# Norm gains on the turned rows, a pool stage without folds, and two more slots in an eight-core decoder trunk

## The diff under test

The gains are read as 24 rows of 128, turned once by TensorE in the attention stage, and kept as one column per channel (GAINS). The FFN input is turned without gains and multiplied by them on the way out of PSUM (HTF). The pool input takes no gain before the window product; its gain is multiplied after it. The pooling table is scaled by ScalarE's and VectorE's own operand, without PTF. The window and group products use three passes into 64 rows instead of stacked ones with a fold. The mean square is summed through the bias of the logarithm. Between the steps of the pool stage one item is split at a time. The RAW ring's extra slots go from 12 to 14, the WH ring's from 2 to 3; of the row loads SCALE (64 rows) stays.

```diff
-RAW_SLOTS, RAW_EXTRA, W_SLOTS, W_EXTRA = 16, 12, 5, 2
+RAW_SLOTS, RAW_EXTRA, W_SLOTS, W_EXTRA = 16, 14, 5, 3
...
@@ sync
+            for j, row in enumerate((0, 1, 3)):
+                sp.dma_start(GROWS[j * KT:(j + 1) * KT, :], rows_in[row, 0, :].rearrange("(k p) -> k p", p=P)).then_inc(gains_loaded, 16)
...
-                    sp.dma_start(GAIN0[:], rows_in[0]).then_inc(gain0_loaded, 16)
-                elif i == ROWS_AFTER:
-                    sp.wait_ge(xg_done, 2)
-                    for j, row in enumerate((GAIN_MIX1, SCALE, GAIN_FFN1)):
-                        sp.dma_start(row[:], rows_in[1 + j]).then_inc(rows_loaded, 16)
+                elif i == SCALE_AFTER:
+                    sp.dma_start(SCALE[:], rows_in[2, 0:MAIN, :]).then_inc(scale_loaded, 16)
@@ scalar
+                nc.scalar.activation(GAINS[:].rearrange("p j k -> p (j k)"), bank(0)[:, P:P + 3 * KT], ACT.Copy).then_inc(gains_ready, 1)
...
             def inverse_rms(norm, rows=OWN):
+                act.wait_ge(sq_done, 2 * norm + 2)
                 act.wait_ge(ssum_done, norm + 1)
-                nc.scalar.activation(RT[0:rows, norm:norm + 1], SSUM[0:rows, norm:norm + 1], ACT.Ln, bias=EPSC[0:rows, :],
-                                     scale=1.0 / D).then_inc(rt_ln, 1)
+                nc.scalar.activation(RT[0:rows, norm:norm + 1], SS[0:rows, 2 * norm + 1:2 * norm + 2], ACT.Ln,
+                                     bias=SSUM[0:rows, norm:norm + 1], scale=1.0 / D).then_inc(rt_ln, 1)
...
             def ffn(layer, rows):
+                if layer:
+                    refill("pool", 1, lag=2)
                 for n in range(2):
                     square_half(norm, n, rows)
                     turned_hi(layer, n, rows)
+                inverse_rms(norm, rows)
                 if layer:
                     refill("gu", layer, 0, 0)
-                inverse_rms(norm, rows)
...
             inverse_rms(N_POOL)
-            act.wait_ge(pt_scaled, 1)
-            nc.scalar.activation(PTT[:, :, 0:MAIN], PTF[:], ACT.Copy).then_inc(pt_hi, 1)
+            nc.scalar.activation(PTT[:, :, 0:MAIN], TABLE[:], ACT.Copy, scale=RT[:, N_POOL:N_POOL + 1]).then_inc(pt_hi, 1)
+            pool_input_hi(1)
             for n in range(2):
+                hi(split[0])
                 act.wait_ge(pf_done, n + 1)
                 nc.scalar.activation(PP[:, 4 * n:4 * n + 4, 0:MAIN], PF[:, 4 * n:4 * n + 4, :], ACT.Copy).then_inc(pp_hi, 1)
-            for n in range(2):
-                refill("pool", n, lag=2)
-            for n in range(2):
-                low(FOLD_POOL + n, GU[n], "pool", n)
@@ vector
+            def first_mean_square(norm, rows=OWN):
+                dve.wait_ge(sq_done, 2 * norm + 1)
+                nc.vector.tensor_scalar(SSUM[0:rows, norm:norm + 1], SS[0:rows, 2 * norm:2 * norm + 1], 1.0 / D, EPS,
+                                        ALU.mult, ALU.add).then_inc(ssum_done, 1)
...
+            def gained(layer, n, rows):
+                dve.wait_ge(turn_done, 2 * layer + n + 1)
+                dve.wait_ge(gains_ready, 1)
+                k = slice(4 * n, 4 * n + 4)
+                nc.vector.tensor_tensor(HTF[:, k, 0:rows], TURN[n][:, 0:4 * rows].rearrange("p (k t) -> p k t", k=4),
+                                        GAINS[:, G_FFN[layer], k].unsqueeze(2).broadcast_to([P, 4, rows]), ALU.mult)\
+                    .then_inc(htf_done, 1)
+            def pool_scaled(n):
+                dve.wait_ge(w_used, USED["pool", n])
+                dve.wait_ge(scale_loaded, 16)
+                nc.vector.tensor_tensor(YS[0:MAIN, cols], GU[n][0:MAIN, :], SCALE[:, cols], ALU.mult).then_inc(ys_done, 1)
+            def pool_residual(n):
+                nc.vector.tensor_tensor(X[0:MAIN, cols], YS[0:MAIN, cols], X[0:MAIN, cols], ALU.add).then_inc(resid_done, 1)
+            def pool_input_lo(n):
+                nc.vector.tensor_tensor(HPL[:, cols], X[:, cols], HPH[:, cols].bitcast(F32), ALU.subtract).then_inc(hp_lo, 1)
...
             def ffn(layer, rows):
...
+                if layer == 0:
+                    attention_residual(0)
+                    gained(layer, 0, rows)
+                    attention_residual(1)
+                else:
+                    refill("pool", 1, lag=2)
+                    pool_scaled(0)
+                    pool_residual(0)
+                    pool_scaled(1)
+                    gained(layer, 0, rows)
+                    pool_residual(1)
+                first_mean_square(norm, rows)
+                turned_lo(layer, 0, rows)
+                gained(layer, 1, rows)
+                turned_lo(layer, 1, rows)
                 if layer:
                     refill("gu", layer, 0, 0)
-                sum_halves(norm, rows)
...
-            nc.vector.tensor_scalar(PTF[:], TABLE[:], RT[:, N_POOL:N_POOL + 1], None, ALU.mult).then_inc(pt_scaled, 1)
             dve.wait_ge(pt_hi, 1)
+            nc.vector.scalar_tensor_tensor(PTT[:, :, MAIN:2 * MAIN], TABLE[:], RT[:, N_POOL:N_POOL + 1],
+                                           PTT[:, :, 0:MAIN].bitcast(F32), ALU.mult, ALU.subtract).then_inc(pt_lo, 1)
+            pool_input_lo(1)
             for n in range(2):
+                lo(split[0])
                 dve.wait_ge(pooled_done, n + 1)
-                nc.vector.tensor_copy(PF[:, 4 * n:4 * n + 4, :], src[:, :, 0:MAIN]).then_inc(pf_half, 1)
-                nc.vector.tensor_tensor(PF[:, 4 * n:4 * n + 4, :], src[:, :, MAIN:2 * MAIN], PF[:, 4 * n:4 * n + 4, :], ALU.add)\
-                    .then_inc(pf_done, 1)
+                nc.vector.tensor_tensor(PF[:, k, :], TURN[n][:, 0:4 * MAIN].rearrange("p (k t) -> p k t", k=4),
+                                        GAINS[:, G_POOL, k].unsqueeze(2).broadcast_to([P, 4, MAIN]), ALU.mult).then_inc(pf_done, 1)
@@ tensor
             def all_token_stats():
                 pe.wait_ge(x_summed, 3)
+                pe.wait_ge(gains_loaded, 48)
+                nc.tensor.transpose(bank(0)[:, P:P + 3 * KT], GROWS[:], IDENT[0:3 * KT, 0:3 * KT])
...
             def turn_input(layer, n, rows):
-                pe.wait_ge(xg_done, 4 * layer + n + 1)
+                pe.wait_ge(resid_done, RESID[2 * layer + 1] + n + 1)
...
-                nc.tensor.matmul(dst, HPH[:, ch], PTT[:, g, :], start=c % 4 == 0, stop=False, skip_group_check=True)
-                mm = nc.tensor.matmul(dst[:, 0:MAIN], HPL[:, ch], PTT[:, g, 0:MAIN], start=False, stop=True,
-                                      skip_group_check=True)
+                mm = passes(dst, HPH[:, ch], HPL[:, ch], table[:, 0:MAIN], table[:, MAIN:2 * MAIN], c % 4 == 0, True, check=True)
...
-                    nc.tensor.matmul(dst, PP[:, c, :], wh[:, w], start=j == 0, stop=False, skip_group_check=True)
-                    mm = nc.tensor.matmul(dst, PP[:, c, :], wl[:, w], start=False, stop=j % 2 == 1, skip_group_check=True)
+                    mm = passes(dst, PP[:, c, 0:MAIN], PP[:, c, MAIN:2 * MAIN], wh[:, w], wl[:, w], j == 0, j % 2 == 1, check=True)
                 mm.then_inc(w_used, 1)
-            for n in range(2):
-                fold(FOLD_POOL + n, GU[n])
```

More of the change, by code:

```diff
@@ L160 @@
 RAW_USE = [sum(RAW_SLOT[j] == RAW_SLOT[i] for j in range(i)) for i in range(len(ITEMS))]
-ROWS_AFTER = next(i for i in range(len(ITEMS)) if (RAW_BEFORE[i] or 0) >= PLACE["gu", 0, 1, 0])
+SCALE_AFTER = next(i for i in range(len(ITEMS)) if (RAW_BEFORE[i] or 0) >= PLACE["gu", 0, 1, 0])
 def splits_until(i, lag):
@@ L218, in build @@
         MQ = sb("MQ", [OWN, HEADS])
+        GROWS = sb("GROWS", [3 * KT, P])
+        GAINS = sb("GAINS", [P, 3, KT])
         TABLE = sb("TABLE", [OWN, len(WINDOWS), MAIN])
@@ L262, in build @@
             with ExitStack() as between:
-                PTF = sb("PTF", [OWN, len(WINDOWS), MAIN], where=between)
                 PTT = sb("PTT", [OWN, len(WINDOWS), 2 * MAIN], F32R, between)
@@ L268, in build @@
             YS = sb("YS", [OWN, D], where=later)
-            SCALE = sb("SCALE", [OWN, D], where=later)
-            GAIN_FFN1 = sb("GAIN_FFN1", [OWN, D], where=later)
-            sb("VALUES_REST", [P, 704], where=later)
+            SCALE = sb("SCALE", [MAIN, D], where=later)
+            HTF = sb("HTF", [P, KT, OWN], where=later)
+            WH.append(sb(f"WH{W_SLOTS}", [P, ITEM], F32R, later))
+            sb("VALUES_REST", [P, 64], where=later)
             with ExitStack() as whole:
[L274 to L277, removed]
+                RAW += [sb(f"RAW{RAW_SLOTS + 10 + s}", [P, ITEM], where=whole) for s in range(4)]
+            WL += [sb(f"WL{RAW_SLOTS + 10 + s}", [P, ITEM], F32R, later) for s in range(4)]
+            WH += [sb(f"WH{W_SLOTS + s}", [P, ITEM], F32R, later) for s in range(1, W_EXTRA)]
             LOW = [sb(f"LOW{s}", [P, HALF], F32R, later) for s in range(2)]
-            with ExitStack() as between:
-                GAIN0 = sb("GAIN0", [OWN, D], where=between)
-            GAIN_MIX1 = sb("GAIN_MIX1", [OWN, D], where=later)
```

(94 more changed lines are left out.)

11 lines of the change are left out of this document (4 added, 7 removed).

## The computation

```python
for i in range(2):                                   # D_MODEL 1024, SEQ 512, D_FF 2816
    h = rmsnorm(x, mix_norm[i])                      # x * rsqrt(mean(x*x) + EPS) * gain
    if i == 0: x = x + stick_breaking_attention(h, w_qkv, q_gain, k_gain, w_o)
    else:      x = x + multiscale_pool_mixer(h, w_grp, scale)
    h = rmsnorm(x, ffn_norm[i])
    gu = h @ w_gu[i]                                 # gate | up
    x = x + (silu(gate) * up) @ w_down[i]
# pool mixer: four channel groups, trailing causal mean over 2/4/8/16 tokens minus the token,
# then a 256x256 linear map per group, then a scale per channel: y * scale
```

## Where the time went without the edit

| | |
|---|---|
| time, median of 2 | 379.14 us |
| the profiled execution's time / its span | 379.26 us / 377.5 us |
| spans of the 8 cores | 374.4 to 377.5 us |
| busy | PE 338.0 (90%), DVE 294.7 (78%), ACT 272.3 (72%) |
| DMA | 92.11 MB, mean 244 GB/s |
| row loads (GAIN0, GAIN_MIX1, SCALE, GAIN_FFN1) | 4 of 320 KB |

### Its profile

How to read it: one execution, slowest core, us unless ns; L and a number is a source line. 1 busy time by engine, 2 the same in 40 slices (tenths; PEclk the granted TensorE clock), 3 DMA queues, 4 the chain that set the end, 5 groups by cost and what they waited for, 6 DMA issues and landing times.

```text
span 377.5 us, 5004 instructions; the slowest of 8 cores (374.4 to 377.5 us)
## 1 busy us (share of the span) xinstructions
PE 338.0 (90%) x1761; PEld 257.5 (68%) x1761; DVE 294.7 (78%) x396; ACT 272.3 (72%) x408; POOL 5.8 (2%) x19
## 2 busy tenths in 40 slices
PE   1839999999999999997999999999476798888995
PEld 1628878988899998974666666666365576666753
DVE  2608778475876765887999999989488689999994
ACT  4653848565775668468987877868365999999990
POOL 4000000000000000100000000000000000000000
PEclk9988999989999999999999999999866989999999
DMA  6995998513111112399999999999999999999960
GB/s 154 304 305 200 271 333 274 170 56 111 58 49 64 58 56 60 114 303 320 339 339 243 360 327 352 338 326 301 349 336 342 318 322 336 337 349 307 318 248 14
DMA packets 26632, 92.11 MB, mean 244 GB/s; under 512 B 3264, under 2 KB 3344, under 8 KB 26608
## 3 DMA queue, kind: packets, MB, share of 16 engines
q1 hardware_dynamic: 26608, 91.79, 75.6%
HBM read 91.52 MB, written 0.26 MB: 243 GB/s over the span
## 4 chain that ended last, share of the span: by engine, by line
PE 68%; DVE 17%; issue 4%; DMA 4%; ACT 3%; SPq 3%; ACTq 0%; DVEq 0%
PE PS L1052 19%; PE PS L1053 19%; PE PS L1054 19%; DVE WL L747 12%; DMA MASKF<-in_mask 4%; PE PS L1252 3%; PE PS L1253 2%; ACT WH L465 2%; SPq L388 1%; DVE F L957 1%; PE PS L1166 1%; PE PS L1164 1%; DVE XG L944 1%; SPq L385 1%; SPq L381 1%
## 5 line engine op out<-in xcount | busy, mean ns | idle before, releaser
L747 DVE TENSOR_TENSOR WL<-RAW,WH 128x1024 fp32r<-128x1024 f32 x164 | 192.1, 1217 | 14.5 <-ACT WH L465 14.2
L465 ACT ACTIVATE WH<-RAW 128x1024 fp32r<-128x1024 f32 x164 | 163.4, 1051 | 3.1 <-DMA RAW<-in_weights 2.2
L1052 PE MATMUL PS<-WH,HH 128*128 128x256 f32 x128 | 37.6, 294 | 6.2 <-DVE WL L747 6.2
L1052 PE MATMUL PS<-WH,HT 128*80 128x512 f32 x104 | 41.4, 398 | 1.1 <-DVE WL L747 1.1
L1054 PE MATMUL PS<-WH,HT 128*80 128x512 f32 x104 | 40.9, 394 | 0.0
L1053 PE MATMUL PS<-WL,HT 128*80 128x512 f32 x104 | 40.9, 393 | 0.0
L1252 PE MATMUL PS<-WH,HT 128*128 128x512 f32 x88 | 37.8, 430 | 0.0
L1253 PE MATMUL PS<-WL,HT 128*128 128x512 f32 x88 | 36.6, 416 | 0.0
L1053 PE MATMUL PS<-WL,HH 128*128 128x256 f32 x128 | 36.6, 286 | 0.0
L1054 PE MATMUL PS<-WH,HL 128*128 128x256 f32 x128 | 36.5, 285 | 0.0
L1052 PE MATMUL PS<-HH,WH 128*128 128x512 f32 x64 | 27.5, 430 | 8.7 <-DVE WL L765 7.6
(11 more groups left out here) (168 smaller groups left out, 597.8 us busy)
## 6 DMA issues: line engine op xcount, KB each, us to landing
RAW<-in_weights SPq DMA_DIRECT2D x164, 512.0 KB, 18.5
XT<-in_x_t SPq DMA_DIRECT2D x8, 256.0 KB, 8.1
RAW<-in_weights SPq DMA_DIRECT2D x4, 256.0 KB, 7.9
XOT<-in_x_q_t SPq DMA_DIRECT2D x1, 320.0 KB, 10.4
XQ<-in_x_q SPq DMA_DIRECT2D x1, 320.0 KB, 14.0
X<-in_x_own SPq DMA_DIRECT2D x1, 320.0 KB, 9.9
GAIN<-in_rows SPq DMA_DIRECT2D x1, 320.0 KB, 6.9
GAIN_MIX<-in_rows SPq DMA_DIRECT2D x1, 320.0 KB, 19.0
```

Source lines behind the costliest of these rows:

```text
L465: nc.scalar.activation(WH[W_SLOT[i]][:], RAW[RAW_SLOT[i]][:], ACT.Copy).then_inc(w_hi, 1)
L747: nc.vector.tensor_tensor(WL[RAW_SLOT[i]][:], RAW[RAW_SLOT[i]][:], WH[W_SLOT[i]][:].bitcast(F32), ALU.subtract).then_inc(w_lo, 1)
L1052: nc.tensor.matmul(out_, lh, rh, start=start, stop=False, skip_group_check=check)
```

## Expected

VectorE was taken to set FFN 1's pace, so a shorter pool chain reaches the end: 4.1 us plus 1.2 us for an extra split item, 5.3 us, and 0.3 us at FFN 0. Predicted 373.5 us, range 370.8 to 376.8.

## On the chip

Run time went down by 1.4%.

The changed kernel takes 373.94 us (median of 7 runs) against 379.25 us for the kernel before (median of 6 runs beside it). The ratio is 0.9856, 95% interval 0.9839 to 0.9872: 5.3 us less, 1.4%, inside the range and in the band "within 2%".

What follows compares the result with a forecast made beforehand.

Steps and rivals of the forecast that it cites:

- The first product 4.1 us earlier: Pool stretch: FFN 1's first SwiGLU product at about 293.5 us instead of 297.61 us, 4.1 us earlier.
- the forecast said 2: Front of the window product: XG, PTF and the sum of the squares go, with their handovers, about 2 us.
- Filling the waits for the window products with two splits: Pool stage: two splits fill waits of VectorE that were idle; no size of their own given.
- The third pass of the group product gives back about 1 us at the low clock: Pool stage, group product: its third pass costs about 1 us of the gain at the low clock.
- The folds and their two copies go: Pool stretch: the folds and their two copies of 0.6 us leave the serial chain.
- ScalarE's wait of 1.74 us goes: Norm before FFN 1: root's inputs ready before the splits, so the 1.74 us wait goes; 1.28 us table load stays.
- One more item already split, 1.2 us: At FFN 1's first product, the extra WH slot has one more item already split, worth 1.2 us.
- 0.3 us earlier: Start of FFN 0 and its splits: 0.3 us more gain counted.
- The loads should not hold the gain back: DMA engines, full from about 160 us, end some 2 us before ScalarE's last rounding; 1 MB less saves about 3 us.

## Afterwards

### Why the prediction was nearly right, and which steps missed

The forecast was 373.5 us in a range of 370.8 to 376.8 us; measured were 373.94 against 379.25 us. The main cause is the one it named: between the last residual of FFN 0 and the first SwiGLU product of FFN 1 (the pool stretch) the serial chain became 4.8 us shorter on the median core (30.45 to 25.65 us), in front of an FFN 1 in which VectorE sets a pace of 5.2 us a unit before and after. With 1 MB of loads taken out of the kernel before, the time stood still (379.15 us, ratio 0.9995), so the smaller loads were not the gain. Of the 4.8 us, 1.3 us (splits in the waits) and 0.6 us (order of the norm) are shown by kernels that differ in that alone; the rest is read from the traces.

- "The first product 4.1 us earlier": 4.8 us. By parts, which are measured in different kernels and only roughly add up: the first window product comes 1.7 us sooner after the residual (4.91 to 3.17 us; XG, PTF and the sum of squares gone from its front; the forecast said 2). Filling the waits for the window products with two splits brings 1.3 us, as the kernel without these splits shows (25.65 against 26.94 us, and 1.2 us in time); the forecast counted them without a price. Having the norm's sum and root ahead of the splits brings 0.6 us of this stretch when it is moved alone in the kernel before. About 1.2 us are left, a net of gains and losses that no run takes apart. The largest gain among them is the residual chain without XG: from the first YS to FFN 1's first product 4.8 us before (282.59 to 287.41), 3.5 us on the slowest core after (278.79 to 282.29), 3.6 us on the median core. Against it stand the passes of the next point.
- "The third pass of the group product gives back about 1 us at the low clock": the window product got a third pass as well, and for that the forecast had no term. From the first window product to the first group product TensorE had 16 products and was busy for 3.62 of 5.00 us before; after it has 24 and on core 1 is busy for all of 5.10 us at a granted clock of 0.50. Eight more products 0.21 us apart are 1.7 us, an estimate for a core at that clock. So the chain of the pool stage, which waited for handovers before, is now in part TensorE's, and how long the part takes goes by the clock: 3.55 us where the granted clock stayed at 1.00 for its first 1.8 us, 5.14 us where it was 0.50 throughout.
- "The folds and their two copies go": they go, but they were not on the chain. In the kernel before VectorE ran its four splits from 278.04 to 282.67 us and began the scaled residual at 282.59 us without a wait; the copies and folds lay beneath the splits. The first fold, which the first half of the scaled residual needed, ended at about 282.0 us, 0.6 us ahead of that start. No experiment took them away alone.

```profile
278.04 4.63 DVE L747 TENSOR_TENSOR WL<-RAW,WH 128x1024 fp32r<-128x1024 f32 x4 [0.53 <-ACT WH L465]
282.59 0.68 DVE L980 TENSOR_TENSOR YS<-PS,SCALE 64x512 f32<-64x512 f32 x1
...
281.52 0.98 PE L1227 MATMUL PS<-LOW,FOLD 128*128 128x512 f32 x2 [0.68 <-ACT LOW L665]
```

- "ScalarE's wait of 1.74 us goes": it went, but was worth 0.6 us in its stretch, since what follows then waited for TensorE (0.53 us on core 4 of the kernel before with only the norm's order changed).
- "One more item already split, 1.2 us": the mechanism is there, the tail (from the last SwiGLU product to the end) is 25.3 us on an undisturbed core instead of 26.4 us. But the same ring has seven items instead of six split in front of FFN 0's first SwiGLU product, which comes 0.8 us later than before and not 0.3 us earlier, and with the old number of slots the changed kernel took 374.71 us, ratio 0.9879, within the uncertainty of 0.9856. The net 1.2 us did not show. FFN 0 as a whole took 98.0 us before and after.
- "The loads should not hold the gain back": this step failed. The margin between the last landing and ScalarE's last rounding was read as about 2 us in the kernel before, and 1 MB less as 3 us more; against these 5 us stood a shift of 5.3 us and an extra item of lead. The margin was smaller than read: on two of the eight cores of the kernel before ScalarE already waited 0.15 to 0.2 us for a load at the end, as here on core 3:

```profile
365.36 1.06 ACT L465 ACTIVATE WH<-RAW 128x1024 fp32r<-128x1024 f32 x1 [0.20 <-DMA RAW<-in_weights]
```

In the changed kernel ScalarE waits for loads on every core in the end of FFN 1, 1.2 to 3.8 us. On the slowest core the LOW copy, which brings the low rows' sum to the fold, stands behind such waits, TensorE idles 3.0 us for it, and the tail is 28.3 us instead of 25.3. With 2.1 MB less to load the waits are gone on all cores, all tails are 25.2 to 25.4 us, and the kernel takes 372.58 us, about 1 us less by the ratios, whose intervals overlap. With the 1 MB back it takes 376.47 us, about 2 us more by the ratios, whose intervals just do not meet (0.9878 to 0.9943 against 0.9839 to 0.9872). So the same megabyte is worth 0 us in the kernel before and, by these times, about 2 us in the changed one: it was needed to keep the gain, and did not make it.
- A difference that the forecast had no term for: the units of FFN 1, 53.5 to 52.7 us from the first to the last SwiGLU product. In the kernel before the third product is 6.0 to 6.1 us behind the second on six of eight cores and 5.20 us on the other two. On core 0 the granted clock of 301 to 306 us was 0.66; on core 3, with 5.20 us, it was 1.00, though TensorE had waited the same 1.64 us for a LOW copy just before on both. What decides which core is hit stays open. In the changed kernel two of eight cores lose these 0.9 us, and they are the two whose pool stretch was 0.9 us shorter than the median (24.7 us), so that they gain nothing on the others. And the kernel before with 1 MB less, whose FFN 1 is the same work, lost them on three cores instead of six without being faster over its runs. So the 0.8 us are what two profiled executions differ by; that the change brings them is not shown.

That the time came out 0.4 us from the forecast is in part luck, for several errors cancelled: 0.7 us more in the pool stretch, which itself holds a missed cost of TensorE and an unpriced gain of the splits, stood against slots and loads that gave 1 to 2 us less than counted, and the slowest core of the changed kernel began the first attention residual 1.4 us earlier than that of the kernel before, in a stretch whose median did not change (168.05 and 168.06 us).

### What to carry to other kernels

A chain of small steps between two long stages is worth its full length only until the next stage's second limit (here the loads) is reached. Read how far the last load lies ahead of the last use, on every core, and subtract the shift. Work that is independent (a split of a later item) placed in the waits of such a chain pays 0.6 us apiece here, but an extra slot that only makes the row of splits in front of the first dependent step longer can give back what it brings. In an in-order queue a small copy that another engine needs should not stand behind work that can wait for a load; this is drawn from the trace of one core, and no run here moved the copy. And a pass added to a product between two handovers is free only while TensorE has idle time there: 16 products in 3.62 of 5.00 us left room for some, not for eight more at the low clock.

### What the runs showed of the hardware

A kernel on its loads becomes uneven: the tails of the eight cores differ by 0.1 us in the kernel before and by 3.0 us in the changed one (25.26 to 28.30). Over 300 to 345 us the changed kernel's core 1 drew 330 GB/s with its DMA engines fully busy. The Trainium skill, "HBM Reference", section "Specifications (TRN2)", gives about 358 GB/s as a core's share of its domain; the 330 GB/s measured here with all eight cores loading lie 8% below it, and the measured rate is the one to plan with.

A short starvation costs TensorE twice. After the 3.03 us of idleness at 353.3 to 356.3 us in the changed kernel the granted clock of 356 to 361 us was 0.66, and products of 512 columns started 0.43 us apart, the lower of the two levels (1.2 GHz), where they had started 0.23 us apart before. The Trainium skill, "TensorE: Matmul & The Clock Gate", section "Wait — 56ns, not 53.3ns?", puts such a product at 426.7 ns from start to start at the low level and 215.7 ns at the high one; the trace agrees at the low level and has 0.23 us at the high one.

The clock can also fall inside a stretch that is only partly busy. These are the windows of the kernel before on core 0 (stretch, busy us and instructions of TensorE, its weight loads, VectorE, ScalarE, GpSimd, then the granted clock, the DMA share and GB/s), where 301 to 306 us ran at 0.66:

```profile
296.00:301.00 5.00, 3.52 (x15) 2.19 (x13) 3.97 (x5) 4.96 (x7) 0.00 (x0) 1.00 1.00 314
301.00:306.00 5.00, 4.75 (x13) 3.53 (x13) 4.94 (x6) 4.57 (x6) 0.00 (x0) 0.66 1.00 302
```

And on core 3, with nearly the same work ahead of it, where it did not fall:

```profile
296.00:301.00 5.00, 3.25 (x14) 2.05 (x13) 3.97 (x5) 4.94 (x8) 0.00 (x0) 1.00 0.97 288
301.00:306.00 5.00, 4.48 (x20) 3.04 (x19) 4.94 (x7) 4.92 (x8) 0.00 (x0) 1.00 1.01 319
```
